# Tile 1's expert weights: thirteen groups' one-hot factor built ahead, nineteen groups compared in 16 bit, five groups between four rows

**Trace summary.** How to read it: one execution, slowest core, us unless ns; L and a number is a source line. 1 busy time by engine, 2 the same in 40 slices (tenths; PEclk the granted TensorE clock), 3 DMA queues, 4 the chain that set the end, 5 groups by cost and what they waited for, 6 DMA issues and landing times.

```text
span 1334.0 us, 13048 instructions
## 1 busy us (share of the span) xinstructions
PE 1092.6 (82%) x4321; PEld 729.6 (55%) x4321; DVE 967.6 (73%) x2135; ACT 308.2 (23%) x844; POOL 665.9 (50%) x570
## 2 busy tenths in 40 slices
PE   6998899886776576658666735689999999999997
PEld 3444773443333576324456735566666666666664
DVE  2731388898978699938888899989965666666666
ACT  2240222232201132120454557950000000000000
POOL 1210058455565455536675567566674454444453
PEclk9998999998889688877678865789999999999999
DMA  8996489779999899988998888789999999999998
GB/s 328 342 362 247 134 334 381 269 284 393 348 388 376 311 339 380 377 313 314 325 358 299 286 295 294 229 284 410 401 410 409 409 410 409 409 409 409 410 409 320
DMA packets 167348, 460.64 MB, mean 345 GB/s; under 512 B 14912, under 2 KB 36848, under 8 KB 167024
## 3 DMA queue, kind: packets, MB, share of 16 engines
q0 software_dynamic: 74784, 271.66, 54.5%
q1 hardware_dynamic: 92496, 188.14, 37.9%
HBM read 453.41 MB, written 6.34 MB: 345 GB/s over the span
## 4 chain that ended last, share of the span: by engine, by line
DMA 34%; PE 31%; DVE 15%; ACT 9%; issue 6%; POOL 5%; SPq 0%; DVEq 0%; ACTq 0%
DMA rows_ring<-in_peer_v,expert 16%; DMA rows_ring<-in_peer_u,expert 7%; DMA ring<-in_w_in 7%; DVE rows_ring L1719 6%; PE wide L1290 5%; POOL rows_ring L705 4%; PE accumB L1043 4%; PE accumA L1043 4%; DVE x L1724 3%; PE accumB L1064 2%; PE accumA L1064 2%; ACT hot L979 2%; DMA ring<-in_w_out 2%; PE accumA L1290 1%; ACT arena L738 1%
## 5 line engine op out<-in xcount | busy, mean ns | idle before, releaser
L705 POOL DMA_INDIRECT rows_ring<-in_peer_u,expert x384 | 495.5, 1290 | 374.5 <-DVE dots L1719 274.3
L1719 DVE CUSTOM_DVE_ANT_0 rows_ring<-rows_ring,arena 128x1024 f32<-128x1024 f32 x384 | 458.7, 1224 | 89.5 <-DMA rows_ring<-in_peer_u,expert 86.7
L1340 PE MATMUL wide<-ring,arena 128*128 128x512 f32 x1024 | 440.2, 592 | 0.8 <-issue 0.7
L1340 PEld LDWEIGHTS wide<-ring,arena 128*128 128x128 f32 x1024 | 302.2, 295 | 138.2 <-issue 1.7
L1724 DVE SCALAR_TENSOR_TENSOR x<-rows_ring,dots,x 128x1024 f32<-128x1024 f32 x128 | 164.4, 1285 | 95.9 <-DMA rows_ring<-in_peer_v,expert 95.3
L705 POOL DMA_INDIRECT rows_ring<-in_peer_v,expert x128 | 127.8, 998 | 137.5 <-DVE x L1724 126.2
L1016 PE MATMUL transB<-ident,arena 128*128 128x128 f32 x165 | 32.3, 325 | 43.4 <-ACT arena L738 16.5
L1325 PE MATMUL accumA<-arena,hot 128*128 128x128 f32 x128 | 24.2, 349 | 33.9 <-issue 23.6
L738 ACT ACTIVATE arena<-transB 128x512 f32<-128x512 f32 (+2 forms) x44 | 24.7, 564 | 113.2 <-PE transB L1016 95.8
L1016 PEld LDWEIGHTS transB<-ident,arena 128*128 128x128 f32 x165 | 21.8, 163 | 52.0 <-ACT arena L738 20.3
L1043 PE MATMUL accumA<-ring,arena 128*128 128x512 f32 (+1 forms) x96 | 40.2, 576 | 4.8 <-DMA ring<-in_w_in 3.6
(11 more groups left out here) (304 smaller groups left out, 1431.7 us busy)
## 6 DMA issues: line engine op xcount, KB each, us to landing
ring<-in_peer_v SPq DMA_DIRECT2D x128, 512.0 KB, 6.8
arena<-in_w_in SPq DMA_DIRECT2D x15, 2048.0 KB, 16.2
ring<-in_w_in SPq DMA_DIRECT2D x9, 2048.0 KB, 16.6
arena<-in_w_pq SPq DMA_DIRECT2D x7, 2048.0 KB, 13.3
ring<-in_w_pq SPq DMA_DIRECT2D x5, 2048.0 KB, 14.5
arena<-in_w_out SPq DMA_DIRECT2D x4, 2048.0 KB, 10.4
arena<-in_w_br_a SPq DMA_DIRECT2D x3, 2048.0 KB, 13.9
ring<-in_w_br_b SPq DMA_DIRECT2D x3, 2048.0 KB, 10.2
```

The costliest lines, as they stand in the source:

```text
L705: pool.indirect_dma_start(rowbuf[:, n % ROWS, :], None, u_rows if n < U_ROWS else v_rows, index).then_inc(S(f"rows{n % ROWS}"), 16)
L1340: return pe.matmul(wide[:, 2 * t + half, :], dense[t][:, :, b], vblock[:, b % VBLOCKS, half * 512:half * 512 + 512], start=b == 0, stop=b ...
L1719: v.tensor_tensor_reduce(row, row, h2[:, t, :], 1.0, 0.0, ALU.mult, ALU.add, dots[:, t, k:k + 1]).then_inc(S("row_used"), 1)
```

**Timings so far.**

| what | value |
|---|---|
| median of three runs | 1339.55 us (1335.13 to 1344.98) |
| profiled execution, its own time | 1335.79 us |
| span of its profile | 1334.0 us |
| busy: TensorE, VectorE, ScalarE, GpSimd | 82%, 73%, 23%, 50% |
| one row step on VectorE (L1719) | 1,224 ns, x384 |
| one `put` on ScalarE (L954), tile 1 | 580 ns |
| first one-hot of tile 1 on ScalarE starts | 808.24 us |
| product with `peer_v` on TensorE starts | 885.81 us |
| last product on TensorE ends | 1326.05 us |
| last row step on VectorE ends | 1328.15 us |

**Task.**

```python
e = jnp.take_along_axis(cidx, si, axis=-1)         # cidx = i1 * 128 + i2
g = jax.nn.softmax(sv, axis=-1)
ue = u[e]
ve = v[e]
a = jax.nn.gelu(jnp.einsum('nhkd,nd->nhk', ue, hx).astype(jnp.float32), approximate=False)
return jnp.einsum('nhk,nhkd->nd', (g * a).astype(ve.dtype), ve)
```

**Modification.** For tile 1 the 32 groups are parted. For 13 of them, spread evenly over the order, `hot2` is built earlier, between plan steps 48 and 63 while rows run, into arena space that becomes free by then (`one_hots_ahead`); in the stage itself VectorE makes their `hot1` as before. The other 19 are compared in 16 bit as tile 0 does it, and ScalarE makes both factors. The two key tables of tile 1 are transposed ahead (`keys_ahead`); in the stage only the weights are. Five groups instead of four stand between four row steps. The fourth block of `peer_v` is read only after the last group is built.

```diff
@@ -126,11 +126,19 @@
          [route_at(m) for m in (53, 57.5, 75, 80)]]
 
 
-DENSE = [(35, 44, 1.8), (64, 64.5, 4)]
+DENSE = [(35, 44, 1.8), (64, 64.5, 5)]
 
 
 ORDER = [[28, 29, 30, 31] + list(range(4, 8)) + list(range(12, 20)) + list(range(4)) + list(range(8, 12)) + [20, 21, 27] + list(range(22, 27)),
-         list(range(TGROUPS))]
+         []]
+
+
+AHEAD = [22528, 23040, 23552, 24064, 25600, 30208, 18944, 19456, 19968, 20480, 20992, 21504, 22016]
+AHEAD_AT = [48, 49.5, 51, 52, 53.5, 55, 56.5, 57.5, 58.5, 61, 61.5, 62.5, 63]
+EARLY = [n * TGROUPS // len(AHEAD) for n in range(len(AHEAD))]
+LATER = [g for g in range(TGROUPS) if g not in EARLY]
+HELD = [(a - BLOCKS * P) // (TOKENS * P) for a in AHEAD]
+ORDER[1] = [n for n in range(TGROUPS) if n not in HELD] + HELD
 
 
 def tokens_of(t, g):
@@ -309,9 +317,18 @@
         built = [trans[0], accum[0]]
 
 
-        both = part(22528, 1024).bitcast(BF16).rearrange("p (s a k t) -> p s a k t", s=2, a=2, t=TOKENS)
-        places4 = part(23552, 256).bitcast(BF16).rearrange("p (k t) -> p k t", t=TOKENS)
-        keys16 = part(23808, 128).bitcast(BF16).rearrange("p (a n) -> p a n", a=2)
+        both = [a.bitcast(BF16).rearrange("p (s a k t) -> p s a k t", s=2, a=2, t=TOKENS)
+                for a in (part(16384, 1024), ring0[:, 3072:4096])]
+        places4 = [a.bitcast(BF16).rearrange("p (k t) -> p k t", t=TOKENS)
+                   for a in (tables[:, 0:256], cT[:, :, :].rearrange("p a n -> p (a n)"))]
+        keys16 = [a.bitcast(BF16).rearrange("p (a n) -> p a n", a=2)
+                  for a in (own[:, :], new_bias[:, :, :].rearrange("p h k -> p (h k)"))]
+
+        def hot2_of(t, g):
+
+            if t and g in EARLY:
+                return part(AHEAD[EARLY.index(g)], TOKENS * P)
+            return hot2[:, (LATER.index(g) if t else g) % 2, :]
 
         GF = Group("first", [0], {n: a.rearrange("p (t c) -> p t c", t=1) for n, a in qkv_first.items()}, spare(4096, 1024),
                    ixs[:, 0:1, :])
@@ -593,6 +610,8 @@
             for b in range(BLOCKS):
                 if b >= VBLOCKS:
                     sp.wait_ge(S("block_used"), b - VBLOCKS + 1)
+                elif b == VBLOCKS - 1:
+                    sp.wait_ge(S("built"), 2 * TGROUPS)
                 sp.dma_start(vblock[:, b % VBLOCKS, :], i["peer_v"][0, b * P:b * P + P, :]).then_inc(
                     S(f"block_in{b % VBLOCKS}"), 16)
             sp.wait_ge(S("y_ready"), 1)
@@ -926,9 +945,12 @@
                 if t:
                     act.wait_ge(S("built"), TGROUPS * t)
                 bank = built[0][:, 0:3 * P].rearrange("p (a n) -> p a n", a=3)
-                act.activation(turned[:, 1, :], bank[:, 1, :], ACT.Copy, scale=-1.0 if t else 1.0).then_inc(
-                    S("turned_copied"), 1)
-                act.activation(turned[:, 0::2, :], bank[:, 0::2, :], ACT.Copy).then_inc(S("turned_copied"), 1)
+                if t:
+                    act.activation(turned[:, 2, :], bank[:, 2, :], ACT.Copy).then_inc(S("turned_copied"), 1)
+                else:
+                    act.wait_ge(to(C, "logits_read"), 1)
+                    act.activation(turned[:, 2, :], bank[:, 2, :], ACT.Copy).then_inc(S("turned_copied"), 1)
+                    act.activation(keys16[0], bank[:, 0:2, :], ACT.Copy).then_inc(S("turned_copied"), 1)
 
                 def put(g):
 
@@ -955,46 +977,64 @@
                                    built[(g + 1) % 2][:, :].rearrange("p (n b) -> p n b", n=TOKENS),
                                    ACT.Copy).then_inc(S("dense_put"), 1)
 
-                if t == 0:
-                    yield DENSE[0][1] - 1
-                    act.wait_ge(S("turned_copied"), 2)
-                    act.wait_ge(to(C, "transposed"), batch(C, "prob", 1, PAIRS - 1) + 1)
-                    act.activation(keys16, turned[:, 0:2, :], ACT.Copy).then_inc(S("keys16_ready"), 1)
                 for g in range(TGROUPS):
                     yield dense_at(t, g)
                     n = t * TGROUPS + g
                     if g == 0 and t == 0:
                         act.wait_ge(to(B, "logits_done"), 2)
                     elif g == 0:
-                        act.wait_ge(S("turned_copied"), 4)
-                        act.wait_ge(S("iota_set"), 1)
-                    if n >= 2:
-                        act.wait_ge(S("built"), n - 1)
-                    if t == 0:
-                        act.wait_ge(S("compared"), g + 1)
-                        act.activation(chunks(hot2[:, g % 2, :], TOKENS), both[:, g % 2, 1].rearrange("p k t -> p t k"),
-                                       ACT.Copy).then_inc(S("hot2_ready"), 1)
-                    for j, tok in enumerate(tokens_of(t, g)):
-                        if t:
-                            act.activation(hot2[:, n % 2, j * P:j * P + P], iota[:, :], ACT.Abs,
-                                           bias=turned[:, 1, tok:tok + 1]).then_inc(S("apart"), 1)
-                        else:
-                            ins = act.activation(hot1[0][:, g % 2, j * P:j * P + P], both[:, g % 2, 0, :, j], ACT.Copy,
+                        act.wait_ge(S("turned_copied"), 3)
+                    if t == 0 or g in LATER:
+                        m = LATER.index(g) if t else g
+                        act.wait_ge(S(f"compared{t}"), m + 1)
+                        if t == 0 and g >= 2:
+                            act.wait_ge(S("built"), g - 1)
+                        elif t:
+                            act.wait_ge(S("built"), max(n - 1, TGROUPS))
+                            if m >= 2:
+                                act.wait_ge(S("built"), TGROUPS + LATER[m - 2] + 1)
+                        act.activation(chunks(hot2_of(t, g), TOKENS), both[t][:, m % 2, 1].rearrange("p k t -> p t k"),
+                                       ACT.Copy).then_inc(S(f"hot2_ready{t}"), 1)
+                        for j, tok in enumerate(tokens_of(t, g)):
+                            ins = act.activation(hot1[t][:, n % 2, j * P:j * P + P], both[t][:, m % 2, 0, :, j], ACT.Copy,
                                                  scale=turned[:, 2, tok:tok + 1])
-                    if t:
-                        act.wait_ge(S("apart"), TOKENS * (g + 1))
-                        act.activation(hot2[:, n % 2, :], hot2[:, n % 2, :], ACT.Relu, bias=1.0, scale=-1.0).then_inc(
-                            S("hot2_ready"), 1)
-                    else:
-                        ins.then_inc(S("hot1_ready0"), 1)
+                        ins.then_inc(S(f"hot1_ready{t}"), 1)
                     if g:
                         put(g - 1)
                 put(TGROUPS - 1)
 
+            def one_hots_ahead():
+
+                yield AHEAD_AT[0] - 0.5
+                act.wait_ge(S("ahead_turned"), 1)
+                act.activation(turned[:, 1, :], sumB[:, P:2 * P], ACT.Copy, scale=-1.0).then_inc(S("ahead_copied"), 1)
+                act.activation(turned[:, 0, :], sumB[:, 0:P], ACT.Copy).then_inc(S("ahead_copied"), 1)
+                act.wait_ge(to(C, "logits_read"), 1)
+                act.activation(keys16[1], chunks(sumB[:, 0:2 * P], 2), ACT.Copy).then_inc(S("ahead_copied"), 1)
+                for k, g in enumerate(EARLY):
+                    yield AHEAD_AT[k]
+                    if k == 0:
+                        act.wait_ge(S("ahead_copied"), 1)
+                        act.wait_ge(S("iota_set"), 1)
+                        act.wait_ge(to(C, "transposed"), batch(C, "prob", 1, PAIRS - 1) + 1)
+                    elif k == AHEAD.index(25600):
+                        act.wait_ge(to(C, "pair_scored"), 2 * PAIRS)
+                    elif k == AHEAD.index(18944):
+                        act.wait_ge(S("state_stored"), 16 * 15)
+                        act.wait_ge(to(C, "out_done"), 2)
+                    elif k == AHEAD.index(20480):
+                        act.wait_ge(S("picked"), 4 * SAMPLE + 2)
+                    dst = hot2_of(1, g)
+                    for j, tok in enumerate(tokens_of(1, g)):
+                        act.activation(dst[:, j * P:j * P + P], iota[:, :], ACT.Abs,
+                                       bias=turned[:, 1, tok:tok + 1]).then_inc(S("apart"), 1)
+                    act.wait_ge(S("apart"), TOKENS * (k + 1))
+                    act.activation(dst, dst, ACT.Relu, bias=1.0, scale=-1.0).then_inc(S("ahead_ready"), 1)
+
             between = [laid(x) for x in (queries(A), softmax_exps(0), softmax_exps(1), groups(GL, LATE_COPY), steps(B),
                                          gate_copies(B), steps(C), gate_copies(C), queries(B), queries(C),
-                                         softmax_exps(SAMPLE), gelus(0), dense_weights(0), gelus(1), dense_weights(1),
-                                         late_scores(), gelus(SAMPLE))]
+                                         softmax_exps(SAMPLE), gelus(0), dense_weights(0), one_hots_ahead(), gelus(1),
+                                         dense_weights(1), late_scores(), gelus(SAMPLE))]
```

(67 more changed lines are left out.)

**Outcome.** The edit cost 0.79% of the run time.

The change made the kernel slower: 1350.24 us, the median of 11 runs (1344.53 to 1354.69), against 1339.55 us (11 runs, 1334.83 to 1344.98); ratio 1.0079, interval 1.0054 to 1.0103. Ratios leave out two executions that were more than 1.5% above the fastest of their kernel, so they need not be the quotient of the medians given. Row steps are counted from 0.

What follows compares the result with a forecast made beforehand. The prediction took ScalarE to set the pace of tile 1's stage: 62 us instead of 78 saves 16 us, 8 us of row steps come back behind it, net 8 us, so 1332 us, with a range of 1322 to 1344 us.

Steps and rivals of the forecast that it cites:

- 16 us saved in the stage: Tile 1's stage: 62 us after the change where it took 78 us before, 16 us less.
- what bounded the stage: Tile 1's stage before the change: ScalarE, busy 19.71 of 20 us, sets the pace at 2.48 us a group.
- the sums of work: Tile 1's stage after the change: ScalarE's work adds up to 56 us and VectorE's to 59 us.
- with hand-overs between the engines I take 62 us: Tile 1's stage after the change: 62 us long, hand-overs included, with VectorE's sum at 59 us.
- the 8 us given back: Behind tile 1's stage: 6.4 row steps of 0.524 MB no longer pass in it and cost 8 us at 409 GB/s.
- The other side that I named: Tile 1's stage: TensorE's reduced clock keeps groups at 2.3 us, stage 74 us, end 1344 us; no separate chance given.
- nothing for the work moved ahead: Before tile 1's stage: the 25 us of work moved ahead fall where ScalarE has room, with no cost counted.

**Why the prediction was wrong.**

I had forecast 1332 us, 8 us faster: 16 us saved in the stage that builds tile 1's dense weights, less 8 us for gathered rows that fall behind. It became 1350.24 us, 10.7 us slower (ratio 1.0079, 1.0054 to 1.0103). Stretches below are of one profiled execution of each kernel.

**Main cause.** The change lets five groups of tile 1 pass for four row steps instead of four, and the stage did not get shorter (75.0 us against 75.6). So fewer rows are gathered beside it, 31 row steps instead of 35 (by the plan 25.6 instead of 32), and the difference has to be fetched later, when the DMA engines are already full (409 GB/s from 960 to 1300 us): from the end of the stage to the last row step it took 450.4 us instead of 442.3. Shown from both sides: the kernel before with this one number changed from four to five took 1348.26 us against 1338.07 (ratio 1.0092, 1.0059 to 1.0124), and the changed kernel with the number put back to four 1342.13 us (ratio 1.0026, 0.9993 to 1.0059). The stretches account for 8.1 - 0.6 = 7.5 of the 10.7 us. The cause of the rest isn't shown; the work moved ahead, below, is one candidate, and the spread of single executions (10 to 20 us) another.

**Right: what bounded the stage.** ScalarE did set its pace. With five groups for four row steps and nothing else changed it stayed at 19.71 of 20 us busy and the stage at 74.7 us, although VectorE had less to do.

**Right: the sums of work, partly by luck.** I had 56 us for ScalarE and 59 us for VectorE; the profile after shows 51.16 and 61.09 us in the stage. Instructions one behind the other overlap a little, which my sum of single lengths left out (a row step has 1.22 us by itself and adds 1.14 in a row of them), and VectorE worked 32 row steps in the stage and not 25.6; on VectorE the two nearly cancel.

**Wrong: "with hand-overs between the engines I take 62 us".** This is the step that failed. I took the longest engine's sum and added 3 us; it was 75.0 us, with no engine busy for more than 61. VectorE and ScalarE did their work in the order of the program, and the two kinds of group, alternating, tied the three engines into a round of 10.78 us for five groups: VectorE's one-hot for a group built ahead waits until TensorE has read the buffer, the row steps and the next comparison stand behind it in VectorE's order, ScalarE waits for that comparison, and TensorE for ScalarE. VectorE stood idle for TensorE 13.5 us in all. The Trainium skill states this order on its page "PSUM — Partial Sum Buffer", section "Engine vs sequencer instructions", which calls the queues of ScalarE, VectorE and GpSimd strict FIFO; the trace agrees, with VectorE 13.5 us idle ahead of its one-hots while comparisons stood behind them. At 10.78 us for five, 32 groups take 69.0 us; the other 6 us are the stage's start and end and stretches at a lower granted clock (0.56 and 0.69), which no run separates. With own buffers for the two kinds of group the stage took 69.8 us (and the kernel 1343.73 us); with ScalarE in addition making the next group's factors before it copies the last one out, 58.8 us, VectorE then busy 20.00 of 20 us and 58.4 us in all. That is near the 59 us of my sum: it was a lower bound that the program's order did not reach, and I used it as an estimate.

**Right in sum by luck, wrong in weight: the 8 us given back.** I had counted 6.4 row steps of 0.524 MB at 409 GB/s as 8 us, 1.3 us each, and 8.1 us were measured. But only 4 gathers fewer fell in the stage, at 2.0 us each: while the blocks of `peer_v` are read beside them, a row step took 2.0 us on the average (442.3 us for 218), so too many steps at too low a price came out right. In the kernel before with only the number of groups changed to five, 6 gathers were missing and 13.2 us were lost. I set the 8 us against a gain that I had not secured. And the gain itself would have been small: with the stage at 58.8 us, 17 us shorter, 11.4 us were given back behind it and the kernel took 1337.46 us (ratio 0.9991, 0.9962 to 1.0019), no faster than before. TensorE then ends at 1312.75 us, and the rows only at 1326.23. Before the change the two ended 2.1 us apart (1326.05 and 1328.15): the time was bounded by TensorE's 440 us behind the stage and by the DMA engines' bytes at once, and a shorter stage relieved the first only.

**The other side that I named** was a stage of 74 us because TensorE runs at a reduced clock, and 1344 us. The length was nearly right (75.0 us), the time 6 us short, and the clock not the main cause. In the rounds from 836 to 868 us the granted clock was 0.84, higher than the 0.77 of before in these 32 us, and 9 of 15 groups' products took 1.06 to 1.13 us at the full clock of 2.4 GHz instead of up to 2.05 at 1.2 GHz; the round was 10.8 us long all the same. With the same products the stage later took 58.8 us. What the lower clock before and behind these rounds cost is open.

**Probably too low: nothing for the work moved ahead.** I took the 25 us of ScalarE's work between row steps 192 and 256 to fall where it has room. In the profile after that stretch was 139.0 us long instead of 137.4, and the one from row step 128 to 256 no longer at all (294.7 us against 295.9). But the other three kernels with this work moved ahead took 141.9 to 144.9 us for the stretch, and the kernel before with five groups 135.7; VectorE waited up to 12.7 us for ScalarE in it, where the two kernels without had 8.5 and 9.3. With four groups put back 0.26% of the time (0.9993 to 1.0059) was left, which is of that size, but can't be told from zero.

**What to carry to other kernels.**

The busiest engine's sum is only a lower bound of a stage; before counting on it, walk once around the ring of buffers and each engine's order and add up the longest round, above all where two kinds of work alternate. A change that lets a stage do less of a stream beside it spends that stream's time at once, and earns it back only if the stage does get shorter; the price of a step is what it takes where it will land, beside the other stream (here 2.0 us), and not its bytes at the full rate (1.3 us). Where two limits end within 2 us of each other, relieving one of them can be worth next to nothing: here a stage 17 us shorter left the time where it was.

**What was not expected of the hardware.**

TensorE's granted clock was higher in some stages though it did the same products there: 0.69 over the stage of the kernel before, 0.73 after and 0.82 in the one with a stage of 58.8 us (0.91 between 840 and 860 us, where before it was 0.76). The traces don't show why. And profiles differ early on: the one after was 11.3 us late at row step 128, with nothing of the change run by the plan until then, which is more than the effect to be measured. All four kernels with the change in them were late there, by 3.2 to 11.8 us; with one profile of each, whether that is spread or something in the changed program stays open.
